# A decoder step: narrower prompt attention, row-contiguous layouts, and cache copies placed among the projection's weights

## What was changed

Prompt attention works on as many key columns as its query tile can see (128 or 256 per group, not always 256), its transposed queries and keys overwrite the projection's output `za` in place, after the stores that read it, and its score buffers lie in `h`. That frees room for a second key tile, loaded in the same block. All 26 copies are issued between the chunks, none in the attention. `w_in` is laid out chunk by chunk on the host so that each chunk is one contiguous row per partition, and so are `w_pa`, `w_pb`, `w_o`, `w_ple`, `w_ple_gate`; the states `CT` and `C_s` have the sequence as outermost axis, so that a partition's row holds all heads.

```diff
@@ projection, sync
-                sp.dma_start(wraw[:, n % NR, :].rearrange("p (k n) -> p k n", k=nk),
-                             w_in[0].rearrange("(k p) n -> p k n", p=P)[:, k:k + nk, wcol(z0):wcol(z0) + w]).then_inc(s_w[n % NR], 16)
-                if n >= 5 and n % 2 == 1:
+                sp.dma_start(wraw[:, n % NR, :], w_in[n]).then_inc(s_w[n % NR], 16)
+                for _ in range(26 * (n - 4) // 37 - 26 * (n - 5) // 37 if n >= 5 else 0):
                     shift_piece(sp)
@@ prompt attention
-    kv0 = sb(kvs, "kv0", [P, AH * NKEY])
+    kv0, kv1 = sb(kvs, "kv0", [P, AH * NKEY]), sb(kvs, "kv1", [P, AH * NKEY])
-    qkT = sb(ap, "qkT", [P, 12, 4 * P])
-    sS = sb(ap, "sS", [P, 2, 3 * SEQ])
-    pS = sb(ap, "pS", [P, 2, 3 * SEQ])
+    zat = za[:, :, :].rearrange("p t (c n) -> p c t n", c=3)
+    head_of = lambda c, i: zat[:, c, :, i * AD:(i + 1) * AD]
+    turned_of = lambda hd: zat[:, 0:2, :, hd * AD:(hd + 1) * AD]
+    hflat_ = h[:, :, :].rearrange("p t n -> p (t n)")
+    sS = hflat_[:, 0:6 * SEQ].rearrange("p (a n) -> p a n", a=2)
+    pS = hflat_[:, 6 * SEQ:12 * SEQ].rearrange("p (a n) -> p a n", a=2)
+    WIDE = (P, 2 * P)
+    stored_prompt = n_stored[0]
-            sp.dma_start(kv0[:, :], KT_cache[0].rearrange("d h k -> d (h k)")).then_inc(s_kv[0], 16)
-            for _ in range(7):
-                shift_piece(sp)
+            for i, kv in enumerate((kv0, kv1)):
+                sp.dma_start(kv[:, :], KT_cache[i].rearrange("d h k -> d (h k)")).then_inc(s_kv[i], 16)
-                    last = pe.matmul(psS[:, i % 2, g * SEQ:(g + 1) * SEQ], qkT[:, 4 * g + hs, jt * P:(jt + 1) * P],
-                                     qkT[:, 4 * g + hs, 2 * P:4 * P], start=True, stop=True)
+                    last = pe.matmul(psS[:, i % 2, g * WIDE[jt]:(g + 1) * WIDE[jt]], head_of(0, 4 * g + hs)[:, jt, :],
+                                     head_of(1, 4 * g + hs)[:, 0:jt + 1, :], start=True, stop=True)
@@ both evacuating engines, ahead of the transposes' evacuation
+            act.wait_ge(s_stored, stored_prompt)
...
+            dve.wait_ge(s_stored, stored_prompt)
@@ exponential, mask, maximum and scaling alike
-                act.activation(pS[:, i % 2, :], sS[:, i % 2, :], ACT.Exp, bias=nmx[:, i:i + 1],
+                n = 3 * WIDE[UNITS[i][1]]
+                act.activation(pS[:, i % 2, 0:n], sS[:, i % 2, 0:n], ACT.Exp, bias=nmx[:, i:i + 1],
@@ samples' attention, sync
-            for i in range(1, 2 * NB):
+            for i in range(2, 2 * NB):
@@ states
-                    sp.dma_start(place, CT[:, j:j + heads, i].rearrange("p h k v -> p h (k v)")).then_inc(s_ct[i % 4], 16)
+                    sp.dma_start(place, CT[i, :, j:j + heads].rearrange("p h k v -> p (h k v)")).then_inc(s_ct[i % 4], 16)
-                sp.dma_start(C_s[:, :, b].rearrange("p h k v -> p h (k v)"), ctile[b]).then_inc(s_cts, 16)
+                sp.dma_start(C_s[b].rearrange("p h k v -> p h (k v)"), ctile[b]).then_inc(s_cts, 16)
-            sp.dma_start(wa, w_o[0].rearrange("(k p) n -> p k n", p=P)).then_inc(s_wa, 16)
+            sp.dma_start(wa, w_o).then_inc(s_wa, 16)
```

## The program it belongs to

```python
z = rmsnorm(h, norm1) @ w_in                 # 1024 -> 10760 columns
hA, C, n, m = mlstm_branch(...)              # 4 heads x 256, matrix state C of 256 x 256 per head and sequence
for g, (win, dil) in enumerate(((128, 1), (512, 4), (2048, 16))):     # 4 heads of 128 in each group
    o, lse = attention of group g            # keys at distance 0, dil, 2 dil, ... up to win
hB = combine_groups(outs, lses)              # one softmax over the three groups
h = h + (sigmoid(ga) * (hA @ w_pa) + sigmoid(gb) * (hB @ w_pb)) @ w_o
h = h + moe(rmsnorm(h, norm2), ...)          # top 4 of 32 experts, clamped SwiGLU
h = h + (p @ w_ple) * sigmoid(rmsnorm(h, norm3) @ w_ple_gate)
y = rmsnorm(h, norm_f)
# also returned: new states C, n, m, the prompt's key and value windows,
# and each sample cache shifted by the 4 new tokens
```

## Where the time went without the edit

| | |
|---|---|
| median of three runs | 1573.91 us |
| the profiled execution | 1573.83 us, its span 1572.0 us |
| TensorE busy | 1467.6 us (93%) |
| VectorE / ScalarE busy | 644.1 us (41%) / 218.5 us (14%) |
| DMA | 584.30 MB in 70624 packets, mean 372 GB/s |
| cache copies among the issues | 26, most of 2040 KB |

### Profiler output for the unedited kernel

How to read it: one execution, slowest core, us unless ns; L and a number is a source line. 1 busy time by engine, 2 the same in 40 slices (tenths; PEclk the granted TensorE clock), 3 DMA queues, 4 the chain that set the end, 5 groups by cost and what they waited for, 6 DMA issues and landing times. The chain is left out here.

```text
span 1572.0 us, 20163 instructions
## 1 busy us (share of the span) xinstructions
PE 1467.6 (93%) x8083; PEld 699.2 (44%) x8083; DVE 644.1 (41%) x1041; ACT 218.5 (14%) x395; POOL 0.3 (0%) x5
## 2 busy tenths in 40 slices
PE   6999999968879999999999999999999999999977
PEld 4777777655544443333333333333333333333333
DVE  5555565353356231433333323324333333333343
ACT  3101110231210020111111101101111111011022
POOL 0000000000000000000000000000000000000000
PEclk9999999988989999999999999999999999999988
DMA  5888888698999958999999999999999999999950
GB/s 196 307 314 318 319 319 315 258 358 350 417 390 392 415 226 339 397 429 429 429 427 429 429 429 427 429 428 429 428 429 429 428 429 429 428 428 428 429 207 31
DMA packets 70624, 584.30 MB, mean 372 GB/s; under 512 B 6124, under 2 KB 8656, under 8 KB 42800
## 3 DMA queue, kind: packets, MB, share of 16 engines
q1 hardware_dynamic: 65192, 574.13, 89.4%
q10 hardware_dynamic: 5384, 9.48, 1.7%
HBM read 569.91 MB, written 67.80 MB: 406 GB/s over the span
## 5 line engine op out<-in xcount | busy, mean ns | idle before, releaser
L1898 PE MATMUL eG<-ring,hBT 128*64 128x512 f32 x1008 | 262.6, 599 | 2.6 <-DMA ring<-w 2.6
L1898 PE MATMUL eL<-ring,hBT 128*64 128x512 f32 x1008 | 259.0, 592 | 0.0
L1940 PE MATMUL eY<-ring,hBT 128*64 128x512 f32 x1024 | 233.9, 598 | 22.0 <-ACT hBT L1980 22.0
L2049 DVE SCALAR_TENSOR_TENSOR h<-eS,rgg,h 128x512 f32<-128x512 f32 (+1 forms) x192 | 135.0, 743 | 208.8 <-PE eS L1924 205.0
L2022 DVE TENSOR_SCALAR xT<-eG 128x512 f32<-128x512 f32 x32 | 22.1, 692 | 302.0 <-PE eL L1898 302.0
L1898 PEld LDWEIGHTS eL<-ring,hBT 128*64 128x64 f32 x1008 | 72.4, 137 | 143.9 <-issue 143.9
L429 PE MATMUL psT<-whi,xhi 128*128 128x512 f32 x336 | 136.0, 405 | 0.0
L1940 PEld LDWEIGHTS eY<-ring,hBT 128*64 128x64 f32 x1024 | 67.9, 136 | 144.5 <-issue 114.9
L429 PE MATMUL psT<-wlo,xhi 128*128 128x512 f32 x336 | 131.7, 392 | 0.0
L429 PE MATMUL psT<-whi,xlo 128*128 128x512 f32 x336 | 130.8, 389 | 0.0
L1898 PEld LDWEIGHTS eG<-ring,hBT 128*64 128x64 f32 x1008 | 66.0, 136 | 130.1 <-issue 119.5
(11 more groups left out here) (424 smaller groups left out, 1289.6 us busy)
## 6 DMA issues: line engine op xcount, KB each, us to landing
ring<-w SPq DMA_DIRECT2D x190, 2048.0 KB, 19.2
wraw<-w_in SPq DMA_DIRECT2D x42, 1024.0 KB, 6.8
k_s<-cache_k SPq DMA_DIRECT2D x8, 2040.0 KB, 10.4
v_s<-cache_v SPq DMA_DIRECT2D x8, 2040.0 KB, 31.8
ring<-CT ACTq DMA_DIRECT2D x8, 1024.0 KB, 14.2
C_s<-ring SPq DMA_DIRECT2D x8, 1024.0 KB, 13.4
k_s<-cache_k SPq DMA_DIRECT2D x4, 2032.0 KB, 9.8
v_s<-cache_v SPq DMA_DIRECT2D x4, 2032.0 KB, 9.7
```

The lines of the kernel that those rows point to most:

```text
L1898: last = pe.matmul(ps[64 * hh:64 * hh + 64, :], xgT[:, k % 4, (k // 4) * CAP:(k // 4 + 1) * CAP], src[:, c, col:col + 512], start=False, s ...
L1940: last = pe.matmul(pY[64 * hh:64 * hh + 64, :], acT[:, k % 4, (k // 4) * CAP:(k // 4 + 1) * CAP], ring[:, c, col:col + 512], start=False, ...
L2049: dve.scalar_tensor_tensor(out=x, in0=pSc[c][0:R, :], scalar=rgg[0:R, t:t + 1], in1=x, op0=ALU.mult, op1=ALU.add).then_inc(S["acc"], 1)
```

## Forecast, written ahead of the run

TensorE was taken to bound the projection, a serial round the attention, and DMA part of the next stage. The terms -11 + 4 - 4 - 2 = -13 led from 1573.9 to 1561 us, range 1551 to 1571.

## Measured

New time over old: 0.9899, so faster.

The changed kernel takes 1558.68 us (median of 4 runs, 1557.24 to 1560.80) against 1574.55 us beside it: ratio 0.9899, 95% interval 0.9887 to 0.9911, 15.9 us less. Its profiled execution took 1557.24 us, with a span of 1555.5 us.

A forecast was written before the change was run, and what follows sets the result against it.

The forecast's parts named there:

- -11 for the attention: Prompt attention: four of eight units on 384 instead of 768 columns shorten the serial round, 9 us plus perhaps 2.
- +4 for the projection: Projection: 26 copies instead of 19 among the chunks overfill the DMA engines, about 6 us, partly absorbed by buffers: +4 us.
- -4 for the preloaded key tile: Stage after attention: the second key tile, 1792 KB, is already there, saving 4 of its 4.4 us.
- -2 for the longer rows of the states: Stage after attention: state loads and stores in longer rows save 2 us, since TensorE is mostly busy there.
- The price: Attention units: halving scores 2.77 us, mask 0.96 and maximum 0.95 saves about 2.3 us per narrow unit.
- nothing full in the attention: Prompt attention: no engine is full; each head-and-tile unit is a serial round of about 6 us.
- The sum of shares: Projection: copies take 0.65 of the DMA engines and chunks 0.375, together 1.025 of what they can do.
- The step from TensorE's wait of 6.6 us: Stage after attention: TensorE's 6.6 us wait for value tiles means DMA binds part of it, hence -4 us.
- The rival: Projection: copies starve VectorE's splits, each chunk takes 0.7 us longer, stores land late, about 1580 us; chance of slower 0.06.

## Looking back

### Why the prediction was right, and where its terms were not

Measured is 1558.7 us, 15.9 us less; forecast was 1561 us, from -11 for the attention, +4 for the projection, -4 for the preloaded key tile and -2 for the longer rows of the states. By stage the traces gave -11.2 for the attention, +0.4 for the projection, -5.4 for the block behind it and -0.3 for the rest. The stages that gain were named rightly, and so was what bounds the projection and the attention; that the terms came out so near is in part luck.

**The main cause.** The prompt attention ends 11.2 us sooner (57.2 to 45.9 us), and it ends with an empty DMA queue, so that the next block's loads start at once. Both are needed. With the wide rows put back alone the kernel took 1572.1 us, at the edge of a difference from before (ratio 0.9989, interval 0.9977 to 1.0000); with seven copies put back beside the attention alone 1571.8 us, no difference that can be measured, though the attention itself took 44.0 us there. Narrow rows and early copies together, without tile and layouts, took 1566.0 us, 9.8 us less than before. The preloaded tile and the longer rows bring the rest together; undone alone they cost 5.0 and 6.5 us, each uncertain by about 3 us, so these sizes need not add up to 15.9.

**Attention, forecast -11, measured -11.2: the right sum by luck, for partly the wrong reason.** That the attention is a serial round which narrow rows shorten was right: in all six traces with narrow rows it took 44.0 to 46.8 us, in the two with wide rows 53.6 and 57.2 us. The price was wrong. The prediction took 2.77 us for a score group and halved it. That row was one of the slow ones: the same group took 1.46 us elsewhere in the same trace, where the granted clock was at the higher of its two levels, and 0.83 us when narrow. In the middle rounds the mean granted clock was 0.84 before and 1.00 after; by an estimate from these two traces about 4.9 us of the gain there are narrower rows, about 4.3 the clock. The prediction had no term for the clock. It also called nothing full in the attention, where the DMA engines showed a share of 1.00 from 320 to 340 us; the round did not wait for them.

What the rows show ahead of the loss is idling: TensorE stood 3.40 and 2.10 us before the first two wide rounds with the new buffers, 2.56 and 1.12 us before the narrow ones. Five of the twelve rounds in the two traces with wide rows ran their scores at the lower level, three of 36 in the six with narrow rows. So narrow rows make the loss rarer and do not rule it out (with the old layouts alone put back, a score group with two key tiles took 2.76 us), and idle time alone does not decide, since a wide round that began after 2.10 us of idling ran its scores in 1.46 us. The copies are not the reason: with wide rows and no transfer at all the clock fell to 0.80, and with narrow rows beside full DMA engines it stayed at 1.00. The page "TensorE: Matmul & The Clock Gate" of the Trainium skill, Part 1, says that an idle TensorE falls to the 1.2 GHz level. The traces agree, with the 3.40 us of idling ahead of the first score group of 2.77 us in the kernel before. The same part of the Trainium skill's page says that the number of slow matmuls at a kernel's start varies between runs of one kernel. No run here shows that for the start; in the middle of the kernel the slow groups lie in different places in these traces.

**Moving the copies, forecast +4 us of projection, measured none.** The sum of shares, 0.65 for the copies and 0.375 for the chunks, came near what the engines then showed: 1.01 in the fullest window. (By the shares it started from, 0.86 less 0.475, the chunks keep 0.385.) The failed step was to turn the excess of 0.025 into time. A chunk's median landing went from 6.8 to 8.3 us; with four raw buffers and a chunk every 6.7 us that is far inside the time a chunk has, and TensorE was busy without a gap from 20 to 300 us. This term, and not the others, is most of the 3 us by which the forecast fell short. The old short rows of `w_in` did not change this: the DMA share was 0.97 to 1.01 with them, and TensorE did not stand either.

**What the prediction left out** is what the move gives. It was priced as a cost alone. Left beside the shortened attention, the seven copies keep the queue busy past the attention's end. VectorE then waited 9.1 us for the 0.1 KB of `m_rows`, which was issued behind them, and TensorE 8.3 us for VectorE. With that load issued first the kernel still took 1570.2 us: the key tiles stood behind the copies too, with waits of 4.3 us on TensorE, 3.0 of them for the third tile. The third block took 121.6 us with the copies back, 118.4 us with `m_rows` first and 106.5 us without them; of the 11.9 us between the last two, only some 5 us are found as waits for tiles. The Trainium skill's page "DMA: Bandwidth & Descriptors", section "Queues, rings and completion order", says that descriptors are consumed in ring order on each engine; the trace agrees, with 15.3 us from the issue of that small load to its first use.

**Tile -4, rows -2: sizes without the mechanism.** Undone alone, the tile cost 5.0 us and the rows 6.5 us, each uncertain by about 3 us: the first size agrees, the second was set too low. The step from TensorE's wait of 6.6 us for a value tile to the preloaded key tile is not borne out. With the tile late TensorE waited for no key tile, and for the value tile 4.8 us, no more than the 5.0 us of the changed kernel. In these traces that wait went with the layouts instead: 6.6 us in the two kernels with all the old ones, 5.5 us with all of them old but `w_in`'s. In both traces the third block's third key group ran at the lower clock, in 3.21 and 3.22 us instead of 1.72 us, and that is about 3 of the 3.1 and 5.8 us by which this block grew. With narrow rows and early copies alone the tile is late too, the clock did not fall there, and TensorE reached the fifth key tile 24.6 us after the block's start, as in the changed kernel. How much of either gain is the tile or the rows, and how much the clock's place, stays open.

**The rival did not come.** Chunks were not slowed by 0.7 us each, and the stores landed in time: the first in-place evacuation started 0.73 us after the first transposition (0.66 us before) and waited for TensorE, not for a store.

Open: the wide rows undone cost 14.2 us, more than the 11.2 us of the attention. In that trace the third block was also 4.3 us longer, with key groups at 3.21 instead of 1.72 us at the lower clock. Wide rows are not needed for that: with narrow rows the same group took 3.21 us in the kernel with the late tile and 3.22 us in the one with the old layouts. The ten runs with wide rows lie between 1566.4 and 1572.9 us, and the two fastest have the highest mean granted clocks, 0.985 and 0.983 against 0.979 to 0.982. So part of the 14.2 us is probably the clock's place; why it falls in one trace and not in another is not shown.

### What to carry to other kernels

When a stage is bound by a serial round and a background transfer runs beside it, shorten the round and move the transfer together: here the shorter round alone moved the wait into the next block's loads, and the moved transfer with the wide rows kept gained next to nothing. Fill the DMA engines where the compute engine is the limit and buffers are several deep, and look at what is queued behind a bulk copy, down to the smallest load. Before you halve a matmul's duration, look for the same form elsewhere in the trace: the row may have been taken at the lower clock. Before you credit a part of a change with 3 to 5 us, compare the same matmul groups in both traces: here the place of the lower clock alone made about 3 us in one stage.

### What was not expected of the hardware

The DMA engines ran at a share of 1.01 and 393 GB/s beside a TensorE busy without a gap from 20 to 300 us, and TensorE waited for no chunk. The lower clock comes in stretches whose place differs between the traces: in the changed kernel's trace it lay over the attention's last 7.6 us (0.63), where little hangs on it; with the copies back it lay behind the attention, from 353 to 381 us (0.50 from 365 to 377 us). The changed kernel's own runs, 1557.24 and 1557.47 us at a mean granted clock of 0.985, 1559.88 and 1560.80 us at 0.983, fit such a difference. The mean does not settle it: with the tile late the fastest of four runs, 1560.43 us, had the lowest mean, 0.981.
